# Gate weight slots stored and loaded as two halves with rows of 4096 B

## The diff under test

In DRAM each slot becomes two contiguous halves, [2, 128, 1024], the first with k chunks 0 to 3 and the second with 4 to 7. `load_gate` issues one transfer per half, with 4096 B per partition, and both count on the slot's semaphore; the cast waits for 32 in place of 16. The loads of the other slots (`load_slot`, `load_v2`) stay one transfer each and read two runs of 4096 B per partition.

```diff
-    win_d = din("w_in", [24, 128, 2048])
+    win_d = din("w_in", [24, 2, 128, 1024])
...
             def weight_cast(s):
-                dve.wait_ge(d_wst[s], 16)
+                dve.wait_ge(d_wst[s], 32)
...
             def load_slot(slot, s):
-                pool.dma_start(out=ring[:, s, :, :].rearrange("p k j -> p (k j)"),
-                               in_=win_d[slot]).then_inc(d_ring[s], 16)
+                pool.dma_start(out=ring[:, s, :, :].rearrange("p (h k) j -> p h (k j)", h=2),
+                               in_=win_d[slot].rearrange("h p n -> p h n")).then_inc(d_ring[s], 16)
 
             def load_v2(slot):
                 for j in range(2):
-                    pool.dma_start(out=vW2[:, j, :, :].rearrange("p k j -> p (k j)"),
-                                   in_=win_d[slot + j]).then_inc(d_vw2, 16)
+                    pool.dma_start(out=vW2[:, j, :, :].rearrange("p (h k) j -> p h (k j)", h=2),
+                                   in_=win_d[slot + j].rearrange("h p n -> p h n")).then_inc(d_vw2, 16)
...
             def load_gate(s):
-                sp.dma_start(out=wst[:, s, :], in_=win_d[s]).then_inc(d_wst[s], 16)
+                for half in range(2):
+                    sp.dma_start(out=wst[:, s, 1024 * half:1024 * (half + 1)], in_=win_d[s, half]).then_inc(d_wst[s], 16)
...
-    w_in = np.stack([s.reshape(8, 128, 256).transpose(1, 0, 2).reshape(128, 2048) for s in slots], 0)
+    w_in = np.stack([s.reshape(8, 128, 256).reshape(2, 4, 128, 256).transpose(0, 2, 1, 3).reshape(2, 128, 1024) for s in slots], 0)
```

## What the kernel has to compute

```python
def _layer(x, conv_buf, ...):
    h = _rmsnorm(x, norm_g)
    z = h @ w_in                                   # 1024 x 6144
    a_val, a_gl, a_gate, b_u, b_v, b_gate = split(z, 6)
    a_in = a_val * sigmoid(a_gl)
    a_conv = depthwise_conv(concat([conv_buf, a_in]), conv_w, conv_b)
    a_out = silu(layernorm(a_conv)) * silu(a_gate)
    gated = spatial_gate(layernorm(b_v) in chunks of 128, w_s, b_s)
    b_out = b_u * gated * silu(b_gate)
    return x + concat([a_out, b_out]) @ w_out
```

## Where the time went without the edit

| | |
|---|---|
| time, median of 3 runs | 521.71 us (521.7 to 521.81) |
| profiled execution, span of the slowest core | 519.9 us (cores: 518.1 to 519.9) |
| granted TensorE clock, mean of each core | 0.996 to 0.998 |
| PE busy | 506.3 us, 97% |
| PE busy, 0 to 10, 10 to 20, 20 to 30 us | 7.80, 8.01, 9.26 us |
| PE busy, 30 to 200 us, by stretches | 10.00 of 10, 10.00 of 10, 10.00 of 10, 20.00 of 20 and so on |
| DVE, ACT, POOL busy | 58%, 34%, 17% |
| DMA share of the 16 engines, 10 to 20, 20 to 30, 30 to 40 us | 1.01, 1.00, 0.99 |
| packets of 8 KB or more in the whole span | 588 of 49679 |
| gate slot (1024 KB), issue to landing, median of 4 | 17.8 us |
| other slots (512 KB written), issue to landing, median | 7.6 us |
| SyncE issue of one gate slot | 0.43 us |

### One profiled run, no edit

One profiled execution on the slowest core, in us unless ns is written; L12 is line 12 of the kernel. 1 busy time (PEld: TensorE's weight loads), 2 busy tenths in 40 slices (PEclk: granted clock), 3 DMA queues, 4 the chain that ended last, 5 costly groups with the idle time before them and its releaser, 6 DMA issues.

```text
span 519.9 us, 9209 instructions; the slowest of 8 cores (518.1 to 519.9 us)
## 1 busy us (share of the span) xinstructions
PE 506.3 (97%) x3331; PEld 288.7 (56%) x3331; DVE 301.4 (58%) x635; ACT 176.7 (34%) x257; POOL 90.9 (17%) x121
## 2 busy tenths in 40 slices
PE   8899999999999999999999999999999999999994
PEld 3688545667767767655544455455454444444443
DVE  2445326124585599867588897766675233335443
ACT  4678632111111111145234655547451111111212
POOL 2105210017044070031122200020000000000000
PEclk9999999999999999999999999999999999999999
DMA  8997969608244273460011669999332644435632
GB/s 231 328 323 171 214 172 155 151 13 143 42 83 83 32 118 48 58 107 11 2 52 30 97 98 158 117 140 139 45 58 66 190 142 150 130 124 161 195 136 81
DMA packets 49679, 62.32 MB, mean 120 GB/s; under 512 B 35995, under 2 KB 36363, under 8 KB 49091
## 3 DMA queue, kind: packets, MB, share of 16 engines
q1 hardware_dynamic: 43715, 45.19, 33.9%
q0 software_dynamic: 5632, 16.25, 21.6%
q10 hardware_dynamic: 288, 0.29, 0.2%
HBM read 60.16 MB, written 11.13 MB: 137 GB/s over the span
## 4 chain that ended last, share of the span: by engine, by line
PE 87%; DVE 4%; DMA 3%; issue 2%; POOL 1%; ACT 1%; SPq 0%; DVEq 0%; POOLq 0%; ACTq 0%
PE pp L367 29%; PE pp L412 21%; PE pp L522 20%; PE pp L451 8%; PE pp L425 4%; DMA s_xf<-x 3%; DVE s_smv L933 1%; PE pp L476 1%; PE pp L351 1%; PE pp L534 1%; DVE s_sml L946 1%; POOL s_sml L1255 1%; PE pp L405 0%; PE pp L486 0%; PE pp L505 0%
## 5 line engine op out<-in xcount | busy, mean ns | idle before, releaser
L367 PE MATMUL pp<-s_xT,s_ring 128*128 128x512 bf16 (+2 forms) x1088 | 174.9, 317 | 2.6 <-DVE s_ring L858 1.2
L367 PEld LDWEIGHTS pp<-s_xT,s_ring 128*128 128x128 bf16 x1088 | 92.6, 97 | 79.6 <-issue 3.9
L412 PE MATMUL pp<-s_ring,s_xT 128*128 128x512 bf16 x384 | 85.0, 379 | 0.0
L412 PEld LDWEIGHTS pp<-s_ring,s_xT 128*128 128x128 bf16 x384 | 54.7, 145 | 25.7
L649 ACT ACTIVATE s_th<-pp 128x512 f32<-128x512 f32 x32 | 19.2, 600 | 110.6 <-PE pp L412 110.6
L522 PE MATMUL pp<-s_WO,s_mixA 128*128 128x512 bf16 x240 | 56.7, 379 | 0.0
L522 PE MATMUL pp<-s_WO,s_mixB 128*128 128x512 bf16 x240 | 56.7, 379 | 0.0
L889 DVE SCALAR_TENSOR_TENSOR s_X<-s_th,pp 128x256 bf16<-128x256 f32 x64 | 24.0, 416 | 50.2 <-ACT s_th L649 49.9
L748 ACT ACTIVATE s_yjunk<-s_yb 128x1024 bf16<-128x1024 f32 (+1 forms) x16 | 16.9, 1057 | 89.7 <-DVE s_yb L1077 89.7
L903 DVE TENSOR_SCALAR s_T<-s_Wl,s_M 128x384 bf16<-128x384 bf16 x128 | 42.2, 404 | 0.0
L1281 POOL TENSOR_SCALAR s_rowsf<-s_X 32x2048 f32<-32x2048 bf16 x6 | 32.2, 5372 | 49.3 <-DVE s_aS L884 49.1
(11 more groups left out here) (136 smaller groups left out, 516.8 us busy)
## 6 DMA issues: line engine op xcount, KB each, us to landing
s_xf<-x SPq DMA_DIRECT2D x16, 512.0 KB, 17.0
s_ring<-w_in POOLq DMA_DIRECT2D x16, 512.0 KB, 7.6
s_yb<-x SPq DMA_DIRECT2D x16, 512.0 KB, 4.9
y<-s_yb SPq DMA_DIRECT2D x15, 512.0 KB, 3.8
s_wst<-w_in SPq DMA_DIRECT2D x4, 1024.0 KB, 17.8
s_WO<-w_out POOLq DMA_DIRECT2D x8, 512.0 KB, 7.9
s_vW<-w_in POOLq DMA_DIRECT2D x4, 512.0 KB, 9.4
s_st<-st SPq DMA_DIRECT2D x4, 480.0 KB, 14.0
```

The costliest lines, as they stand in the source:

```text
L367: ins = pe.matmul(out=bk[:, j * 512:j * 512 + n], lhsT=ring[:, s, k, j * 128:(j + 1) * 128], rhs=xT[:, k, col:col + n], start=(k == 0), st ...
L412: ins = pe.matmul(out=bk[:, j * 512:(j + 1) * 512], lhsT=xT[:, k, 2 * u + j:SEQ:PH], rhs=w, start=(k == 0), stop=(k == 7))
```

## Forecast, written ahead of the run

The prediction took the first 30 us to be bound by the input stream on the SyncE queue, and TensorE after 28 us to be all but never idle until the last tiles. On the path 0: 521.7 - 0.1, so 521.6 us, range 520.3 to 522.7.

## On the chip

The kernel needs nearly the same time, 0.28% more.

The changed kernel took 523.24 us (median) against 521.79 us before in the same comparison; the ratio is 1.0028, 95% interval 1.0019 to 1.0036. So it is slower by 0.28%, about 1.5 us, and above the stated range, which ended at 522.7 us. The profiled execution took 522.5 us, and its slowest core (core 0; before it was core 3) spanned 521.0 us.

The account below looks back on a forecast made before the run.

Parts of the forecast that it names:

- the row size would not set the pace of the stream: Input stream on the SyncE queue, first 30 us: same pace with 4096 B rows, 0 us, perhaps 0.1 us either way.
- the further issues would be ahead of need: SyncE, gate slots: four transfers with one more issue each, 0.4 us of SyncE, queue already full.
- the later slots' longer issues: GpSimd queue: 0.71 against 0.56 us of issue, 20 times 0.15 us, or 3 us; on the path 0.
- the 0.71 that was forecast: GpSimd queue: us of issue for a slot read as two 4096 B runs per partition, against 0.56.
- the price of the further transfers: SyncE, gate slots: four more transfers cost 0.4 us of SyncE, ahead of need.
- The premise on the queue: SyncE's input stream in the head: the queue is already full, so the further issues come ahead of need.
- the sum: Whole kernel: on the path 0, 521.7 - 0.1, so 521.6 us.
- The size of the issues: SyncE, gate slots: the four further issues take 0.4 us of SyncE.
- The price given for "slower": Two gate slots ahead of x tile 5 at 260 instead of 323 GB/s cost 1.6 us; slower had chance 0.15.
- its 523.3 us: Kernel time if the two gate slots ahead of x tile 5 ran at 260 instead of 323 GB/s; slower: chance 0.15.

## Review

### Why the prediction was wrong

**What it said.** It said no change, 521.6 us, with a range to 522.7: the row size would not set the pace of the stream, the further issues would be ahead of need because the queue is full, and the later slots' longer issues would be off the path. Measured were 523.24 us against 521.79, ratio 1.0028 (1.0019 to 1.0036).

**The main cause.** The loss comes with the split of the four gate slots: with only these split the kernel was slower by 0.37% (interval 0.24 to 0.50%), with only the twenty later slots changed it was not (1.0002, interval 0.9994 to 1.0011). Most of it goes with the second transfer of each slot: with the same rows of 4096 B but one transfer per slot the ratio was 1.0012 (0.9999 to 1.0026). With the gates alone split the slowest core's span rose by 1.84 us on average (standard error 0.34). It has three parts:

1. *The last store, about 0.4 us.* SyncE got four more instructions at the start of its program, and its last store, some 500 us later, left 0.43 us behind VectorE's last instruction, not 0.09 us, on all eight cores. Four idle waits added to the kernel before gave the same gap and cost 0.10% (mean core 0.37 us, slowest core 0.44), without a transfer more. With twelve instructions more than before the gap was 0.07 us, so what costs is where the last store falls in the program. That a boundary of instruction fetch lies there is an inference: the instruction queue shows one packet more in every kernel with further instructions on SyncE. By the Trainium skill, "Runtime: NRT & Kernel Launch", "Instruction fetch mechanics", such boundaries come every 256 instructions and are mostly hidden. No record here names the boundary; if it is one, it was not hidden here.

2. *The head of every core, about 0.2 us.* The mean span was 519.65 us with the gates alone split and 519.19 us with the four waits alone, which have the late store too: 0.46 us. But 0.27 us of that is the eight late cores of the next point; the other 80 cores have a mean of 519.38 us, 0.19 us above the kernel with the waits. With quarters (four transfers per slot, last store on time) it is 0.23 us without the late cores, and with one transfer per slot 0.15 us. So no run shows that this part comes from the number of transfers.

3. *Single late cores, the largest part, about 0.9 us or somewhat more.* The time is that of the slowest of eight cores. Of 192 spans of the changed kernel and the one with the gates alone split, 16 lay above 521.5 us, up to 523.4, at a granted clock of 0.994 in the mean (0.992 to 0.996), against 0.997 for the other 176; of 400 spans of the kernel before none did. With ten more dummy matmuls in TensorE's gaps of the head, and the same loads, none of 80 did, and the slowest core lost 0.98 us against before in place of 1.84. That is 0.86 us less, although these dummies seem to cost every core about 0.3 us themselves. In a kernel whose loads came later still (each slot split by partitions) the fall is seen directly: after idle times of 3.34 and 3.01 us the granted clock is 0.66 over 5 us, and 48 matmuls take 7.07 us in place of 5.40. No profile of the changed kernel caught a late core, so for it this is argued from the dummies' effect and the spans' clocks, not read from a row. The Trainium skill, "TensorE: Matmul & The Clock Gate", section "What's actually happening", says that TensorE runs at 1.2 GHz when it has been idle and at 2.4 GHz when busy; the trace of the kernel with the later loads agrees, with the fall behind its two long waits.

**The steps that held.** The size of the rows did not set the pace of a full queue: from 3 to 10 us the cores moved 266 GB/s before and 268 after the change. One transfer per slot with the same rows of 4096 B took 1.0012 of the time (0.9999 to 1.0026), so at most a small cost is left for the rows. The later slots cost nothing on the path, although an issue grew to 0.82 us on average and not only to the 0.71 that was forecast.

**The step that failed.** It was the price of the further transfers: "four transfers with one more issue each, 0.4 us of SyncE, ahead of need because the queue is already full", put at nothing on the path. The premise on the queue was right, from 3 us on: before the change the DMA engines' mean share from 3 to 10 us was 1.005. The conclusion was not. The four further instructions alone, as idle waits that move no byte, cost 0.37 us on the mean core, because the sum left out the end of SyncE's program, where a delay of the last store is a delay of the kernel. Left out too was that a gap in the head can cost more than its length once TensorE's clock falls, on one core of eight, and that the slowest core is the time. The size of the issues was too low as well: the first gate slot held SyncE for 1.35 us in two transfers and for 0.43 us in one, and four issues at the old 0.43 us are 1.7 us, not 0.4. The price given for "slower", 1.6 us, was near the measured one by luck: it stood for a slower pace of the stream, 260 in place of 323 GB/s, but from 3 to 20 us the cores moved 294 GB/s on average after the change and 287 before. And its 523.3 us lay outside the stated range.

**What stays open.** What the 0.2 us of the head come from, and why some cores are late. Late cores were 8 of 88 with two transfers per slot, 5 of 64 with four and 2 of 88 with one transfer of the same rows, too few to say that the number of transfers makes them and not the rows. The DMA shares of the first microseconds do not settle it. From 3 to 10 us they go with the row size: 1.005 to 1.008 in four kernels with rows of 8192 B, one of them with two transfers per slot; 0.945 to 0.975 in four with 4096 B, one of them with one transfer; 0.925 with 2048 B. Clearly fewer bytes were moved in that stretch only with rows of 2048 B (244 GB/s) and in the kernel split by partitions (253 GB/s), whose transfers ran slower themselves. Each share is from one profile.

### What to carry to other kernels

The DMA share says how long the engines were busy and not what they moved: read the GB/s of the same stretch beside it, and take a second profile of the same loads before reading a difference of some tenths of a us. In a kernel on eight cores look at the spread of the cores, not only at one trace; filling TensorE's gaps in the head was worth 0.86 us on the slowest core here, since a late load seems to cost its own lateness plus the clock. When a change adds instructions to an engine that issues the last store, compare the gap ahead of that store before and after: here it went from 0.09 to 0.43 us with four instructions and back to 0.07 us with twelve.

### What the runs showed of the hardware that was not expected

- The same last store left 0.09, 0.43 or 0.07 us after its cue, with 0, 4 or 12 more instructions on SyncE.
- Two transfers of 64 partitions each, for a slot of 1 MB, moved data at 178 to 266 GB/s on one core with the DMA engines fully busy, where the transfers over 128 partitions ran at 260 to 348 GB/s in the head of another.
- From 3 to 10 us the mean DMA share was 1.005 with rows of 8192 B and 0.945 with rows of 4096 B, at the same 266 and 268 GB/s.
- A GpSimd issue of two runs per partition took 0.72 us in the median and up to 2.13 us in the changed kernel, against 0.54 us and up to 0.61 us for one run in the kernel before.
